# Projection tiles of a hybrid decoder step: the two token halves as the outermost loop

### What is the reference?

```python
cuts = np.cumsum(IN_SPLITS)[:-1].tolist()
q, k, v, iq, ik, iw, za, cu, zc, gt = jnp.split(x @ w_in, cuts, axis=-1)
...
a_br = (attn * jax.nn.silu(za)) @ w_att_out
c_br = (jax.nn.silu(layer_norm(c, ln_conv_g, ln_conv_b)) * jax.nn.silu(zc)) @ w_conv_out
gate = jax.nn.sigmoid(gt.astype(jnp.float32)).astype(x.dtype)
mixed = gate[..., 0, :] * a_br + gate[..., 1, :] * c_br
return layer_norm(DEEPNORM_ALPHA * x + mixed @ w_o, ln_post_g, ln_post_b)
```

### What was edited?

The two loops of `tile_block` are swapped. Each tile now does its 48 matmuls for the first half of the tokens, then its 48 for the second; before it changed the half every three matmuls. Nothing is added or taken away: same matmuls, same operands, same weight loads, same semaphores. The counting of `each` moves with it: a slice is counted as done when the last half has used it.

```diff
-                for k in range(k0, k0 + kn):
-                    for half in range((TOK - t0) // width):
+                halves = (TOK - t0) // width
+                for half in range(halves):
+                    for k in range(k0, k0 + kn):
                         for m, (b, x) in enumerate(((0, xhi), (0, xlo), (1, xhi))):
                             ins = mm(ps[:, bank + half, 0:width], w[b][:, k, :],
                                      x[:, k, t0 + half * width:t0 + (half + 1) * width],
                                      start=(k == k0 and m == 0), stop=(k == k0 + kn - 1 and m == 2))
-                    if each is not None and k < k0 + kn - 1:
-                        ins.then_inc(each, 1)
+                        if each is not None and half == halves - 1 and k < k0 + kn - 1:
+                            ins.then_inc(each, 1)
                 return ins
```

### Where does the old version spend its time?

One profiled execution on the slowest core, in us unless ns is written; L12 is line 12 of the kernel. 1 busy time (PEld: TensorE's weight loads), 2 busy tenths in 40 slices (PEclk: granted clock), 3 DMA queues, 4 the chain that ended last, 5 costly groups with the idle time before them and its releaser, 6 DMA issues.

```text
span 1594.6 us, 28212 instructions
## 1 busy us (share of the span) xinstructions
PE 1581.8 (99%) x10959; PEld 1498.4 (94%) x10959; DVE 711.9 (45%) x1660; ACT 415.2 (26%) x515; POOL 611.8 (38%) x185
## 2 busy tenths in 40 slices
PE   9999999999999999999999999999999999999997
PEld 9988889999999999999999999999999999988885
DVE  4136777832331110228888888508562222210128
ACT  5234321332322121222222222222451111231120
POOL 5233323323322333344444444664344333333340
PEclk9999999999999999999999999999999999999999
DMA  7344142332334554633333333333344435542223
GB/s 252 81 106 114 46 128 73 82 92 82 88 101 125 140 144 118 187 80 81 80 82 87 88 87 81 81 89 102 95 134 137 138 111 155 189 147 79 79 79 119
DMA packets 246566, 173.82 MB, mean 109 GB/s; under 512 B 10452, under 2 KB 222772, under 8 KB 245620
## 3 DMA queue, kind: packets, MB, share of 16 engines
q1 hardware_dynamic: 241339, 162.00, 35.4%
q10 hardware_dynamic: 5128, 10.41, 1.8%
HBM read 156.31 MB, written 16.80 MB: 109 GB/s over the span
## 4 chain that ended last, share of the span: by engine, by line
PE 96%; DVE 1%; DMA 1%; SPq 1%; POOL 0%; ACT 0%; issue 0%; DVEq 0%
PE ps L1615 75%; PE ps L1601 10%; PE ps L1674 2%; PE ps L1729 1%; PE ps L1857 1%; PE ps L1847 1%; PE ps L1687 1%; DMA raw<-in_w_in_dram 1%; PE ps L1968 1%; PE ps L1598 1%; PE ps L1597 1%; PE ps L1816 1%; PE ps L1765 1%; DVE y L1567 0%; DVE y L1560 0%; PE ps L1756 0%
## 5 line engine op out<-in xcount | busy, mean ns | idle before, releaser
L1615 PE MATMUL ps<-xhi,whi 128*128 128x288 f32 (+2 forms) x2912 | 874.2, 300 | 0.0
L1615 PE MATMUL ps<-xlo,whi 128*128 128x288 f32 (+2 forms) x2912 | 870.7, 299 | 0.0
L1615 PE MATMUL ps<-xhi,wlo 128*128 128x288 f32 (+2 forms) x2912 | 869.0, 298 | 0.0
L725 POOL TENSOR_TENSOR wlo<-raw,whi 128x2048 fp32r<-128x2048 f32 (+1 forms) x113 | 522.2, 4621 | 828.1 <-ACT whi L820 828.1
L1615 PEld LDWEIGHTS ps<-xhi,whi 128*128 128x128 f32 x2912 | 547.3, 188 | 10.8 <-issue 6.7
L1615 PEld LDWEIGHTS ps<-xlo,whi 128*128 128x128 f32 x2912 | 547.0, 188 | 3.9 <-issue 0.7
L1615 PEld LDWEIGHTS ps<-xhi,wlo 128*128 128x128 f32 x2912 | 547.8, 188 | 3.0
L820 ACT ACTIVATE whi<-raw 128x2048 fp32r<-128x2048 f32 (+1 forms) x113 | 215.8, 1910 | 149.7 <-PE ps L1598 116.1
L1601 PE MATMUL ps<-whi,mixed 128*128 128x512 f32 x480 | 147.9, 389 | 0.0
L1451 DVE SCALAR_TENSOR_TENSOR ps<-U,dwT,ps 128x256 f32<-128x256 f32 x232 | 111.5, 480 | 0.0
L1448 DVE SCALAR_TENSOR_TENSOR ps<-U,dwT,ps 128x256 f32<-128x256 f32 x232 | 111.5, 480 | 0.0
(11 more groups left out here) (277 smaller groups left out, 1162.1 us busy)
## 6 DMA issues: line engine op xcount, KB each, us to landing
raw<-in_w_in_dram SPq DMA_DIRECT2D x82, 1024.0 KB, 5.7
raw<-in_w_o_dram SPq DMA_DIRECT2D x16, 1024.0 KB, 5.0
both_gates<-gates_dram SPq DMA_DIRECT2D x16, 576.0 KB, 6.5
raw<-in_w_att_out_dram SPq DMA_DIRECT2D x16, 512.0 KB, 4.2
raw<-in_w_conv_out_dram SPq DMA_DIRECT2D x16, 512.0 KB, 5.5
gates_dram<-tmp_gate ACTq DMA_DIRECT2D x24, 288.0 KB, 2.1
vpage<-in_cache_v_dram SPq DMA_DIRECT2D x32, 128.0 KB, 2.1
kTs<-in_cache_k_dram SPq DMA_DIRECT2D x64, 64.0 KB, 1.8
```

The source lines that it names most:

```text
L725: nc.gpsimd.tensor_tensor(wlo[:, buf, 0:width], raw[:, buf, 0:width], whi[:, buf, 0:width].bitcast(F32), ALU.subtract).then_inc(lo_ready, 1)
L1615: ins = mm(ps[:, bank + half, 0:width], w[b][:, k, :], x[:, k, t0 + half * width:t0 + (half + 1) * width], start=(k == k0 and m == 0), sto ...
```

### What were the times without the change?

| | |
|---|---|
| median of 3 runs | 1597.1 us (1596.9 to 1597.38) |
| the profiled execution's own time | 1596.37 us |
| its span, first to last instruction | 1594.6 us |
| mean granted TensorE clock | 0.998 |
| PE busy | 1581.8 us, 99% of the span |
| DVE, ACT, POOL busy | 711.9, 415.2, 611.8 us |

### What happened to the run time?

About level: a run takes 0.31% more time than it did.

The changed kernel takes 1601.42 us in the median of 8 runs (1601.14 to 1603.94) against 1596.91 us before (8 runs on the same chip, 1596.4 to 1597.38): **4.5 us slower**, ratio 1.0031 with a 95% interval from 1.002 to 1.0042. The prediction was 1600.5 us. Its total is close, but it is so because a stall that was sized too large stands beside a cost that was put at nothing.

The account below looks back on a forecast made before the run. PE, busy 99% of the span, was taken to bound the kernel. Pace 0 plus a 3.34 us stall and 0.1 us restart took 1596.37 to 1599.8 us profiled, 1600.5 us as median; range 1596.8 to 1602.2.

Parts of the forecast that it names:

- a stall that was sized too large: PE waiting ahead of block 87: its chain 5.29 us later, less slack of 1.95 us, makes 3.34 us.
- The term stays 0: PE's matmul pace in the reordered tiles: unchanged by the swap, 0 us; a slower pace had chance 0.05.
- The upper bound of 46 us: Most the 8352 reordered matmuls could lose if staying in a bank had a fixed price per matmul.
- The handover up to SP's issue: From block 84's slice releases through ACT, DVE and POOL to SP's gate loads: issued at 1188.02, 5.29 us later.
- First copy: ACT's first copy after block 84 releases slice 0: starts at about 1170.95, 3.76 us later.
- late gate: Next in ACT's queue after the copies: starts at 1179.58 instead of 1176.90, 2.68 us later.
- last `xlo`: DVE's slice 15, held behind POOL's `split_lo` of block 86: some 4.7 us long, ending at 1187.93, 5.29 us later.
- The DMA leg: From SP's issue of the gates to DVE's start: same 7.4 us as before, landings ranging from 3.9 to 7.6.
- The 0.1 us for PE's start after a wait: Added to PE's stall of 3.34 us ahead of block 87: 0.1 us.
- 1.95 us of slack: Time by which block 87's chain finished before PE needed it in the kernel before: 1.95 us.
- The row speaks against it: Rival at PE's stall: clock falls to half, losing 2.7 us, 1603.2 us; chance 0.08.
- The first rival: At DVE's last `xlo`: POOL doesn't block DVE; 1.3 us late, swallowed by slack, time stays 1597.1; chance 0.16.

Follow-up runs that it names:

- e1: The changed kernel with block 84 alone back in the old order: 1599.57 us, ratio 1.0019.
- e3: The kernel before, same operand order, but two-half tiles (block 84 apart) write 31 of 32 triples to one bank: 1596.77 us.
- e4: The changed kernel's operand order in two-half tiles (block 84 old), but the bank changes at every triple: 1599.83 us.
- e7: The kernel before with only the weights in the new order (block 84 old), multiplying wrong pairs: 1596.53 us.
- e8: The changed kernel's activation and bank order with weights in the old order (block 84 old), multiplying wrong pairs: 1599.71 us.
- e5: The changed kernel with `split_hi` of block 86 moved behind slice 15 of `xhi` on ACT: 1599.77 us, ratio 1.002.
- e10: The kernel before, but matmuls of two-half tiles (block 84 apart) all read the same slice, the first (k0): 1594.29 us.
- e11: The kernel before with another order within each triple, so activations are read xhi, xhi, xlo: 1597.47 us.
- e6: The kernel before with the new order in the 16 tiles of 296 columns alone: 1595.93 us, ratio 0.9996.
- e9: The kernel before, but 288 tiles (block 84 apart) read activation columns 0 to 575, not 16 to 591: 1596.61 us.
- e2: The kernel before with block 84 alone in the new order: 1598.78 us, ratio 1.0013.

### Why was the prediction right, and where it was not?

**Direction and size.** Slower was given 0.58, the time lies within the range, and the loss of 4.5 us stands against 3.4 forecast. By its own steps this is partly luck: a cost of 3.0 us was put at nothing, and the stall was sized 1.9 us too long. The two errors have opposite signs, and what is left of them is the 1.1 us.

**"The term stays 0" (the pace) failed.** It is the term that was sized wrong: it measured 3.0 us (e1). The reasoning compared a tile that changes its bank at every matmul with tiles that change it at every third, saw 0.01 us, and concluded that the order has no price. What it tested was the bank (which in the 15 branch tiles it keeps for 24 matmuls, not 48), and on the bank it was right (e3, e4). But block 85 has the halves innermost within a slice: it goes through the slices k in the same order as the old loop. What the change touched was that order, and no row of before had the new one with two halves. The nearest row was near in the wrong property, and block 85 itself took 0.048 us more once its neighbour was reordered. That the sequence of the activations is what costs is shown (e7, e8); why it does is open. The upper bound of 46 us held; the term should have been left open within about 1 ns a matmul, 8 us, and not given 0.05.

**The handover up to SP's issue was right.** First copy 3.86 us later in the tile's own time (forecast 3.76), late gate 2.78 later (2.68), last `xlo` 4.71 us long behind POOL (4.7), SP's issue at 1188.10 (1188.02). e5 shows the mechanism.

**The DMA leg was mis-sized.** 7.42 us, taken from the one execution, were 5.35 in the kernel after; with the landing of the weights 8.93 and not 10.79 us after SP's issue, the stall came to 1.40 and not 3.34. The 0.1 us for PE's start after a wait was right (0.12). The range had said so of the leg (landings from 3.9 to 7.6), the chosen value had not. The slower of the two gate transfers landed after 7.0 us (before), 7.4, 7.2, 7.2, 6.7, 6.3 (e7, e10, e11, e6, e5) and 5.4, 5.2, 5.0, 5.0, 5.0, 4.9, 4.9 (e3, e1, e4, e9, e2, e8, after). The weights' part of the chain stretched likewise: 9.47 us in e2. I had thought of POOL, which works during the transfer in before and e5 and not in after or e2; but it works in e1, e3, e4, e8 and e9 too, where the landings are short. What splits these landings stays open. While the chain had 1.95 us of slack it cost nothing; now each of its fluctuations is in the time, which fits how far the runs of the two kernels with the stall spread (2.8 us after, 2.2 in e2) against those without (0.8 in e1, 1.0 in e5 and in before).

**"The row speaks against it" (the clock) failed in e2.** The rival had a chance of 0.08, on the ground that PE had stood for 5.1 us at full clock behind its last matmul. In e2's profiled execution PE was idle for 1.82 us, began again at 1204.23, and the clock went to 0.50 at 1204.4 and cost 1.64 us. In the profiled execution of the kernel after PE was idle for 1.24 us and it stayed at 1.00. Whether the runs of the kernel after at 1603.94 and 1602.65 are such cases is not shown: their mean clocks, 0.997 and 0.998, are those of the runs at 1601.4 too. One row at which an engine stood longer without harm does not bound what a shorter stand can do. The Trainium skill, TensorE: Matmul & The Clock Gate, section What's actually happening, says that the chip's activity window runs freely and doesn't start with the kernel's own work; by that rule a wait of one length can cost in one execution and not in the next. The two traces don't speak against it, but they can't show it either, as their waits differ in length.

**The first rival** (POOL doesn't keep DVE out) fell by e5. The Trainium skill, SBUF — State Buffer, section Who interferes with whom, has the rule that decided: issue order says who blocks. The traces agree in both directions: in the kernel after an `xlo` issued 0.5 us behind POOL's instruction takes 4.71 us, and in the earlier trace rows POOL's, issued into DVE's unbroken row, takes 7.10 and not 4.6. In e5 the last `xlo` is over before POOL's instruction begins, and takes 0.740.

**The sum** of the two parts done alone, 3.0 and 2.2, is 5.2 us against 4.5 measured together. The difference is smaller than the spread of either kernel with the stall (2.8 and 2.2 us), and nothing here resolves it.

### What carries over to other kernels?

When a loop is turned, ask for every operand which sequence of addresses it gets, not only which bank or buffer; a row that matches in shape, operands and buffer but not in that sequence doesn't tell its pace, and 3 us over some 8000 matmuls are less than half a nanosecond each. Where a count that releases other engines is raised inside a loop, its move shifts their whole queue, and the order on the engine behind it (here two independent instructions on ACT) can decide whether two others collide. A leg with DMA in a chain that has slack should be priced with its slowest and its fastest landing as soon as the slack is used up.

### What did the runs show of the hardware?

- The pace of fp32r matmuls depends on the sequence in which the moving operands (the activations) are read: 12.561 or 12.615 us for 95 steps of 288 columns, and 12.958 or 12.912 of 296, with opposite signs, for the same operands in two orders (before, after, e4, e8). It does not depend on the bank written (e3, e4), on the order of the weights (e7, e8) or on the order within a triple (e11).
- The single gaps at 288 columns (medians from 127 to 138 ns) follow a pattern that shifts by one slice when all starts move by 64 bytes (e9). It repeats after four slices in the old order and after eight in the new one. The start alone does not set it: with one slice read all the time two paces occur (12.51 and 12.56 us, e10), and the same tile with the same loop takes 12.551 or 12.599 us by the order of the tile before it (block 85).
- PE was idle for 1.82 us and had 3.4 us at half clock from 0.2 us after its return, in one execution (e2); 1.24 us of idle time brought none (after), and 5.1 us behind the last matmul passed at full clock.
- The slower of the same two transfers of 576 KB lands after 4.9 to 7.4 us; among kernels that all have POOL at work beside it, 4.9 (e8) and 7.4 (e7) both occur.
